# One copy of x per core in its own token order, and the first low-part matmuls moved

## What was changed

Each core now gets x with its tokens rotated, so that its own 64 are the last, and the tokens before them stand ahead of them. The tables of distances, the masks and the spatial weights are made on the host in the same order. `xc` is no longer loaded: ScalarE makes it, for each of the eight tiles of x, from the last 128 columns, times the gain. The second set of squares and sums is gone; the sums of the own tokens come from the last 64 columns of the first set. The low part of the first chunk is made in four parts and its matmuls stand between those of the high parts. Among VectorE's instructions the second chunk's split moves ahead of x_lo of tiles 5 to 7.

```diff
@@ sync engine @@
             load(2)
-            sp.dma_start(XC[:, :, :], xcT).then_inc(xc_loaded, 16)
             sp.dma_start(CST[:, 0:NCOL], cst[:, 0:NCOL]).then_inc(cst_loaded, 16)
@@ ScalarE, for k in range(KT) @@
-                act.activation(XSQ[:, k, :], XRAW[:, k, :], ACT.Square).then_inc(xsq_ready, 1)
+                act.activation(XSQ[:, k, :], XRAW[:, k, :], ACT.Square)
+                act.activation(XC[:, k, :], XRAW[:, k, T - P:T], ACT.Copy, scale=GMIX[:, k:k + 1]).then_inc(xsq_ready, 1)
                 if k == 4:
                     high(1)
-            act.wait_ge(xc_loaded, 16)
-            act.activation(XCSQ[:, :, :], XC[:, :, :], ACT.Square).then_inc(xcsq_ready, 1)
@@ VectorE @@
             for k in range(KT):
+                if k < 4:
+                    cols = slice(k * T, (k + 1) * T)
+                    if k < 3:
+                        dve.wait_ge(first_hi, k + 1)
+                    else:
+                        dve.wait_ge(hi_ready, 1)
+                    dve.tensor_tensor(slots[SLOT[0]][1][:, cols], raw(0)[:, cols], WH[:, 0, cols].bitcast(F32),
+                                      ALU.subtract).then_inc(first_lo if k < 3 else lo_ready, 1)
                 dve.wait_ge(xhi_ready, k + 1)
                 dve.wait_ge(xsq_ready, k + 1)
                 dve.scalar_tensor_tensor(XL[:, k, :], ...).then_inc(xlo_ready, 1)
                 if k == 4:
-                    lower(0)
-            lower(1)
+                    lower(1)
...
-            dve.wait_ge(xcsq_ready, 1)
-            dve.tensor_tensor(XC[:, :, :], XC[:, :, :], by_k(GMIX, KT, P), ALU.mult).then_inc(xc_ready, 1)
-            step(dve.tensor_tensor(XCSQ[:, 0:4, :], XCSQ[:, 0:4, :], XCSQ[:, 4:8, :], ALU.add))
-            step(dve.tensor_tensor(XCSQ[:, 0:2, :], XCSQ[:, 0:2, :], XCSQ[:, 2:4, :], ALU.add))
-            dve.tensor_tensor(SSC[:, 0:P], XCSQ[:, 0, :], XCSQ[:, 1, :], ALU.add)
-            dve.tensor_tensor(SSC[:, P:192], XCSQ[:, 0, OWN:P], XCSQ[:, 1, OWN:P], ALU.add).then_inc(xsum_ready, 1)
@@ TensorE, keys, for half in range(2), for u in range(4) @@
                     for j in range(4):
                         pe.matmul(dst[j][:, :], w[:, u * T + j * P:u * T + (j + 1) * P], XH[:, k, :], start=k == 0, stop=False)
+                    if half == 0:
+                        if u < 3:
+                            pe.wait_ge(first_lo, u + 1)
+                        else:
+                            pe.wait_ge(lo_ready, 1)
+                        for j in range(4):
+                            pe.matmul(dst[j][:, :], low(i)[:, u * T + j * P:u * T + (j + 1) * P], XH[:, k, :], start=False,
+                                      stop=False)
                     for v in [u - 1] * (u > 0) + [u] * (u == 3):
                         pe.wait_ge(xlo_ready, 4 * half + v + 1)
                         ...
-                w = low_of(i)
-                for u in range(4):
+                if half == 1:
+                    w = low_of(i)
+                    for u in range(4):
                         ...
-            pe.wait_ge(xsum_ready, 2)
+            pe.wait_ge(xsum_ready, 1)
...
-            pe.matmul(bank[:, 4:5], SSC[:, OWN:192], ONES[:, 0:1], start=True, stop=True)
-            pe.matmul(bank[:, 5:6], SSC[:, 0:P], ONES[:, 0:1], start=True, stop=True).then_inc(rs_summed, 1)
+            for e in range(2):
+                ins = pe.matmul(bank[e * OWN:(e + 1) * OWN, 4:5], RS[:, T - OWN:T], ONES[:, 0:1], start=True, stop=True)
+            ins.then_inc(rs_summed, 1)
@@ host, for each core c @@
+        before = OWN * (CORES - 1 - c)
+        order = (np.arange(T) - before) % T
+        xT = x[order].T
...
-        dist = t - np.arange(T)[None]
+        dist = t - order[None]
```

More of the change, by code:

```diff
@@ L103, with build @@
 SPLIT = [C["keys"], C["keys"] + 1, C["vals"], C["mk0"], C["mk1"], C["mv"], C["mv"] + 1]
-def build(nc, w0, wst, x0T, xT, xcT, xo, memT, cst, rows, end, out):
+def build(nc, w0, wst, x0T, xT, xo, memT, cst, rows, end, out):
     import concourse.bass as bass
@@ L164, in build @@
         RSM = at("rs_mem", o, [P, MEM]); o += MEM
-        SSC = at("ss_chunk", o, [P, 192]); o += 192
         U = at("u", o, [P, 4 * OWN]); o += 4 * OWN
@@ L199, in build @@
         a0 = o
-        XCSQ = at("xc_sq", o, [P, KT, P])
         KS = at("k_slc", o, [P, T]); o += T
@@ L270, in build @@
         x_loaded = [sem(f"x_loaded{m}") for m in range(len(XPART))]
-        cst_loaded, xc_loaded = sem("cst_loaded"), sem("xc_loaded")
+        cst_loaded = sem("cst_loaded")
         mem_loaded, h_loaded, rows_loaded = sem("mem_loaded"), sem("h_loaded"), sem("rows_loaded")
@@ L276, in build @@
         chunk_used = sem("chunk_used")
-        first_hi, hi_ready, lo_ready = sem("first_hi"), sem("hi_ready"), sem("lo_ready")
+        first_hi, hi_ready, first_lo, lo_ready = sem("first_hi"), sem("hi_ready"), sem("first_lo"), sem("lo_ready")
         zeros_ready = sem("zeros_ready")
@@ L280, in build @@
         xsq_ready, xsum_ready = sem("xsq_ready"), sem("xsum_ready")
-        xc_ready, xcsq_ready = sem("xc_ready"), sem("xcsq_ready")
         blocks_padded = sem("blocks_padded")
@@ L419, in _ @@
             pool.wait_ge(rt_read, 1)
-            step(root(RT[:, 0:6]))
+            step(root(RT[:, 0:5]))
             pool.tensor_scalar(RT[:, 7:8], RT[:, 4:5], 0.5, None, ALU.mult).then_inc(rt_ready, 1)
@@ L467, in _ @@
                     act.activation(WH[:, 0, cols], raw(0)[:, cols], ACT.Copy).then_inc(first_hi if k < 3 else hi_ready, 1)
-                act.activation(XSQ[:, k, :], XRAW[:, k, :], ACT.Square).then_inc(xsq_ready, 1)
+                act.activation(XSQ[:, k, :], XRAW[:, k, :], ACT.Square)
+                act.activation(XC[:, k, :], XRAW[:, k, T - P:T], ACT.Copy, scale=GMIX[:, k:k + 1]).then_inc(xsq_ready, 1)
                 if k == 4:
                     high(1)
-            act.wait_ge(xc_loaded, 16)
-            act.activation(XCSQ[:, :, :], XC[:, :, :], ACT.Square).then_inc(xcsq_ready, 1)
             high(C["vals"])
             act.wait_ge(rs_summed, 1)
-            act.activation(RT[:, 0:6], turn("rs_tok")[:, 0:6], ACT.Copy, bias=EPS).then_inc(rt_read, 1)
+            act.activation(RT[:, 0:5], turn("rs_tok")[:, 0:5], ACT.Copy, bias=EPS).then_inc(rt_read, 1)
             act.wait_ge(rs_spread, 1)
@@ L537, in _ @@
                     act.wait_ge(chunk_used, C["v"] + 2)
-                    act.activation(VZ[:, 0, :], lin("v")[:, :], ACT.Copy, scale=RT[:, 5:6])
-                    act.activation(VZ[:, 1, :], lin("v")[:, :], ACT.Square, scale=RT[:, 5:6]).then_inc(v_sq, 1)
+                    act.activation(VZ[:, 0, :], lin("v")[:, :], ACT.Copy, scale=RT[:, 3:4])
+                    act.activation(VZ[:, 1, :], lin("v")[:, :], ACT.Square, scale=RT[:, 3:4]).then_inc(v_sq, 1)
                 if t == 4:
@@ L981, in _ @@
                         for j in range(4):
-                            pe.matmul(dst[j][:, :], w[:, v * T + j * P:v * T + (j + 1) * P], XL[:, 4 * half + v, :], start=False,
-                                      stop=False)
-                w = low_of(i)
-                for u in range(4):
[L986 to L989, removed]
+                            ins = pe.matmul(dst[j][:, :], w[:, v * T + j * P:v * T + (j + 1) * P], XL[:, 4 * half + v, :],
+                                            start=False, stop=False)
+                if half == 1:
+                    w = low_of(i)
+                    for u in range(4):
+                        k = 4 * half + u
+                        for j in range(4):
+                            ins = pe.matmul(dst[j][:, :], w[:, u * T + j * P:u * T + (j + 1) * P], XH[:, k, :], start=False,
+                                            stop=k == KT - 1)
                 ins.then_inc(chunk_used, 1)
-            pe.wait_ge(xsum_ready, 2)
+            pe.wait_ge(xsum_ready, 1)
             bank = new_turn("rs_tok")
@@ L1013, in _ @@
             ins.then_inc(chunk_used, 1)
-            pe.wait_ge(xc_ready, 1)
+            pe.wait_ge(xsq_ready, KT)
             bank = new_turn("gate")
@@ L1369, in by_position @@
         return by_tile(v)[:, KPERM]
-    xT, memT = features(x), features(mem)
-    head = np.zeros((P, HEAD), x.dtype)
-    head[:, 0:KT] = by_tile(f["norm_mix"][0])
-    x0T = np.concatenate([head, xT[:, 0, :]], axis=1)
-    xT = np.ascontiguousarray(x.T[P:])
+    memT = features(mem)
+    lead = np.zeros((P, HEAD), x.dtype)
+    lead[:, 0:KT] = by_tile(f["norm_mix"][0])
     w0 = np.ascontiguousarray(wst[0].reshape(P, 4, T).transpose(1, 0, 2).reshape(4 * P, T))
@@ L1383 @@
         own = np.arange(OWN * c, OWN * (c + 1))
-        other = np.arange(OWN * (c ^ 1), OWN * ((c ^ 1) + 1))
-        chunk = np.concatenate([other, own])
+        before = OWN * (CORES - 1 - c)
+        order = (np.arange(T) - before) % T
+        xT = x[order].T
         cst = np.zeros((P, NCOL), x.dtype)
@@ L1410 @@
         col("fold", p % OWN == np.arange(P)[None] % OWN)
```

(15 more changed lines are left out.)

## The computation

```python
xn = rmsnorm(h, norm_mix[l])                      # h: 512 x 1024
proj = xn @ w_in[l]
q, kvc, kvs, kvw, uv, g_raw = jnp.split(proj, SPLITS, axis=-1)
k_cmp = compress(kvc[:, :, 0], ...)               # blocks of 32 tokens, stride 16
o_nsa = nsa_attention(q, k_cmp, v_cmp, k_slc, v_slc, k_win, v_win, nsa_gates)
u, v = jnp.split(jax.nn.gelu(uv), 2, axis=-1)
o_sgu = chunked_sgu(u, v, ...)                    # chunks of 128 tokens, lower triangle
mixed = mg[:, :, 0] * (o_nsa @ w_proj_a[l]) + mg[:, :, 1] * (o_sgu @ w_proj_b[l])
h = h + mixed @ w_out[l]
...                                               # cross-attention into 256 tokens, SwiGLU, final norm
```

## Where the time went without the edit

| what | value |
|---|---|
| median of 3 executions | 245.35 us (244.15 to 245.58) |
| the profiled execution | 245.56 us |
| its span on the slowest core (3) | 243.8 us |
| spans of the eight cores | 241.9, 240.4, 243.2, 243.8, 239.3, 239.6, 240.8, 239.5 us |
| mean granted TensorE clock, cores 0 to 3 / 4 to 7 | 0.907 / 0.936 |
| TensorE busy (core 3) | 231.6 us, 95% |
| VectorE, ScalarE, GpSimd busy | 77.6, 70.1, 10.4 us |
| moved by DMA | 76.58 MB, mean 314 GB/s |

### One profiled run, no edit

One profiled execution on the slowest core, in us unless ns is written; L12 is line 12 of the kernel. 1 busy time (PEld: TensorE's weight loads), 2 busy tenths in 40 slices (PEclk: granted clock), 3 DMA queues, 4 the chain that ended last, 5 costly groups with the idle time before them and its releaser, 6 DMA issues.

```text
span 243.8 us, 3216 instructions; the slowest of 8 cores (239.3 to 243.8 us)
## 1 busy us (share of the span) xinstructions
PE 231.6 (95%) x1316; PEld 129.0 (53%) x1316; DVE 77.6 (32%) x169; ACT 70.1 (29%) x134; POOL 10.4 (4%) x24
## 2 busy tenths in 40 slices
PE   8779999999999999999979999889999999999992
PEld 8648889955643444557636977633323323533320
DVE  1266953500527659563092231020101101100001
ACT  5677201062153557344421312220110110120002
POOL 2000404000000101000000000000000000000000
PEclk9988889988898999999998888999888888889989
DMA  5999999999999999999999999579999999999971
GB/s 147 305 333 330 341 341 337 321 343 337 323 325 354 335 339 336 335 313 345 336 343 351 335 348 331 203 226 327 300 335 328 352 335 347 331 347 339 295 278 43
DMA packets 12516, 76.58 MB, mean 314 GB/s; under 512 B 1363, under 2 KB 1620, under 8 KB 4054
## 3 DMA queue, kind: packets, MB, share of 16 engines
q1 hardware_dynamic: 12358, 76.25, 94.0%
q10 hardware_dynamic: 144, 0.13, 0.2%
HBM read 76.12 MB, written 0.26 MB: 313 GB/s over the span
## 4 chain that ended last, share of the span: by engine, by line
PE 59%; issue 30%; DMA 4%; DVE 2%; SPq 1%; ACT 1%; POOL 1%; POOLq 0%; DVEq 0%; ACTq 0%
PE lin L933 20%; DMA x_raw<-xT 4%; PE lin L1032 3%; PE lin L1057 3%; PE heads L1216 3%; PE score L1057 2%; PE score L1216 2%; PE lin L1011 2%; PE score L1076 2%; PE turn L1084 2%; PE score L988 2%; PE lin L1046 2%; PE heads L1095 2%; PE turn L988 2%; PE turn L946 1%
## 5 line engine op out<-in xcount | busy, mean ns | idle before, releaser
L933 PE MATMUL lin<-w_raw,h_turned 128*64 128x512 f32 (+1 forms) x224 | 49.8, 602 | 0.2 <-issue 0.2
L933 PEld LDWEIGHTS lin<-w_raw,h_turned 128*64 128x64 f32 x224 | 17.0, 150 | 27.6 <-issue 25.4
L933 PE MATMUL lin<-w_raw,xc 128*64 128x512 f32 x96 | 24.7, 651 | 0.0
L933 PE MATMUL lin<-w_raw,hidden 128*64 128x512 f32 x72 | 17.6, 641 | 0.0
L881 DVE SCALAR_TENSOR_TENSOR ffn_tanh<-ffn_tanh,turn 128x256 f32<-128x256 f32 (+1 forms) x6 | 2.4, 400 | 43.7 <-ACT ffn_tanh L614 43.7
L644 DVE TENSOR_TENSOR w_lo<-w_raw,w_hi 128x2048 fp32r<-128x2048 f32 x7 | 16.0, 2286 | 0.9 <-ACT w_hi L458 0.9
L448 ACT ACTIVATE tok<-lin,rq 128x512 f32<-128x512 f32 (+1 forms) x7 | 4.4, 628 | 36.3 <-PE lin L933 28.3
L458 ACT ACTIVATE w_hi<-w_raw 128x2048 fp32r<-128x2048 f32 x6 | 11.5, 1911 | 7.8 <-PE lin L1057 5.7
L933 PEld LDWEIGHTS lin<-w_raw,xc 128*64 128x64 f32 x96 | 6.4, 146 | 10.9 <-issue 10.9
L933 PEld LDWEIGHTS lin<-w_raw,hidden 128*64 128x64 f32 x72 | 5.3, 145 | 11.3 <-issue 10.2
L649 DVE SCALAR_TENSOR_TENSOR x_lo<-x_raw,x_hi 128x512 fp32r<-128x512 f32 x8 | 6.0, 752 | 14.2 <-ACT x_sq L468 14.2
(11 more groups left out here) (245 smaller groups left out, 388.0 us busy)
## 6 DMA issues: line engine op xcount, KB each, us to landing
w_raw<-wst SPq DMA_DIRECT2D x65, 1024.0 KB, 16.1
w_raw<-wst SPq DMA_DIRECT2D x4, 512.0 KB, 25.5
w_raw<-w SPq DMA_DIRECT2D x4, 256.0 KB, 6.3
x_raw<-xT SPq DMA_DIRECT2D x2, 512.0 KB, 10.6
mem_raw<-memT SPq DMA_DIRECT2D x1, 1024.0 KB, 9.9
cst<-cst SPq DMA_DIRECT2D x1, 848.0 KB, 17.4
x_raw<-xT SPq DMA_DIRECT2D x3, 256.0 KB, 6.0
xc<-xcT SPq DMA_DIRECT2D x1, 512.0 KB, 15.3
```

Source lines behind the costliest of these rows:

```text
L933: ins = pe.matmul(dst[s * OWN:(s + 1) * OWN, 0:width], x, w[:, (2 * u + s) * width:(2 * u + s + 1) * width], start=first and u == 0, stop= ...
```

## Expected

TensorE was taken to set the pace to about 150 us, with loads binding as well near the end. Of a 3.8 us lead the slowest core keeps 3.0: 245.35 - 3.0 = 242.4 us, range 240.6 to 245.0.

## On the chip

The kernel now needs 1.1% less time.

| what | before | after |
|---|---|---|
| median of 4 executions | 245.44 us | 242.73 us |
| ratio, with its 95% interval | | 0.989 (0.985 to 0.994) |
| the profiled execution | 245.56 us | 242.81 us |
| its slowest core's span | 243.8 us (core 3) | 241.0 us (core 2) |
| mean granted clock, cores 0 to 3 / 4 to 7 | 0.907 / 0.936 | 0.901 / 0.926 |

A forecast was written before the change was run, and what follows sets the result against it.

The forecast's parts named there:

- TensorE's lead: From the second chunk's start on, TensorE should be about 3.8 us ahead, unless the clock takes some back.
- the end of the first half: TensorE's matmuls on the first chunk, low part now in the gaps between arrivals, should end near 17.5 us.
- The forecast start of 18.19 us for the second chunk: Second chunk's high part is ready at 16.28 + 1.91 = 18.19 us; TensorE's second half should then start about 3.8 us sooner.
- the start without the change: Before the change, TensorE spends 17.95 to 22.0 us on the first chunk's low part; the second chunk waits until then.
- The copy on ScalarE: One further 128-column copy per x tile, estimated at 0.25 us from the 0.61 us of the 512-column square.
- the last x_lo: Second half's last x_lo moves behind the second chunk's split, to about 23.6 us, before TensorE reaches it near 25.5.
- The loads as the second bound: Near the end loads bind too; removing 512 KB saves 1.5 us, and core 4 hardly has more to give.
- Core 3 can take the whole lead: Core 3, the slowest, can take all 3.8 us: its limit is 4.4 us of slot waits + 1.5 us of load.
- the slowest core gains 3.0 us: Most likely end-to-end gain on the slowest core, part of the 3.8 us being lost to clock and loads.
- Core 2, which I had placed between core 3 and core 4: Core 2, span 243.2 us: how much it has to give was put between cores 3 and 4, without a number.
- The way to the other side: TensorE, denied early idle time, gets a lower clock after 35 us: 246.5 us; slower by over 1% given 0.06.

## Review

### Why the prediction was right in size, and which of its steps missed

The measured cause: the low part's matmuls of the first weight chunk now run, in four parts, in gaps in which TensorE had waited for x and weights. On the slowest core of before that put TensorE 3.0 us ahead at the end of the keys (the sums of squares start at 31.87 and not 34.87 us). The slower cores, granted a mean clock of about 0.90, are bound by TensorE, so they keep the lead: on cores 0 to 3 it was 2.3 us on average at the sums of squares, and their spans fell by 2.3 us on average. Nothing was separated on this first chip; the halves of the change were, on three others.

- On the fourth chip, cores with a mean clock of 0.90 took 240.6 us with the parts (and 1 in place of 18 opening matmuls on a constant), 244.4 us without the parts and with dummy matmuls in the same gaps, and 243.7 us before the change.
- On the second chip the loads were slower (327 to 331 GB/s on core 0 from 60 to 110 us; 334 to 340 on the third and fourth) and kept pace with TensorE. There the parts alone brought cores of 0.90 1.3 us (244.0 against 245.3).
- The removed load of 512 KB brought such cores nothing: with the load gone but without the parts they took 245.4 us on the second chip, against 245.3 before.

One limit remains. On the first chip the clock of such cores went up and down over the whole span; on the others the traces show it falling for good once, after 110 us. The mean is the same, the course is not.

- **TensorE's lead, forecast as 3.8 us.** The mechanism was right, the size off: 3.0 us on core 3. The step that missed is the end of the first half, put at 17.5 us: it came at about 19.3. I had counted arrivals as the bound, but after the change TensorE itself is. It does not wait from its first matmul on x at 7.32 us on, and a pair of matmuls that took 0.46 us at 10 us takes 0.53 at the granted clock of 0.81 from 14 us on. So its start counts in full: the sums of squares come 24.5 to 24.7 us after it on every core. On core 3 it was 0.85 us later than before, because the opening matmuls on a constant took 3.86 and not 3.02 us. The forecast start of 18.19 us for the second chunk was 19.26, and the start without the change, counted as 22.0, was 22.27.
- **The copy on ScalarE, estimated at 0.25 us.** It took 0.39 us. It cost nothing: the last x_lo, forecast for 23.6 us, ended at 23.8, and TensorE asked for it at 26.6.
- **The loads as the second bound.** Right. Core 4 was 2.7 us ahead at 145 us and ended no sooner, its waits for weights growing from 2.7 to 4.8 us. At full clock, on the third chip, the kernel without the parts and the whole change both have cores of 236.8 us against 238.9 before: there only the load counts, 2.1 us, which was estimated at 1.5. With 2 MB less to load, cores of full clock fell to 235.9 us on the second chip, from 241.5 in the kernel without the parts.
- **Core 3 can take the whole lead, and the slowest core gains 3.0 us.** Core 3 gained 4.3 us, more than its lead of 3.0 at the keys, and ceased to be the slowest. The rest came with the clock: at the scores against the memory tokens its lead was 4.2 us, and the clock granted from 35 to 60 us was 0.92, before 0.89. Core 2, which I had placed between core 3 and core 4, was 1.3 us ahead at the sums of squares, gained 2.2 in all and now sets the time. The slowest span fell by 2.8 us and the time by 2.7, where 3.0 was forecast. That the sum came so close is in part luck: the lead was too large, core 3 got about 1 us more from the clock (an estimate, 4.2 less 3.0 us), and the core that now sets the time had not been sized.
- **The way to the other side, a lower clock.** As a whole it did not happen in the comparison (mean clock 0.907 and 0.936 before, 0.901 and 0.926 after), but on single cores it did. Core 1 was 1.4 us ahead at the sums of squares and 0.2 us at the scores against the memory tokens, with a clock of 0.82 and not 0.91 from 45 to 60 us. Cores 6 and 7 ran at 1.00 from 14 to 24 us before the change and at 0.81 after it. Whether the change did this is not shown by one execution each. On the third chip it happened in full, and larger than I put it (246.5 us): the changed kernel took 255.1 us beside 242.3 before, with pairs of cores at a mean below 0.885 in 5 of 5 executions (at 0.81 from about 14 to 170 us in the trace). Without the parts the kernel had no such pair in 10 and took 240.6 us; with the parts alone it had one in 4 of 5; the kernel before had one in 2 of 13. So on that chip the parts bring it in nearly every execution. On the second and fourth chips the kernel before had such a pair in 14 of 14 and took 260.9 and 258.0 us, the variants with the parts in 3 of 16, and those without them in 2 of 8. There every variant fell less often than the kernel before, with or without the parts. Filling the gaps with dummy matmuls brought no such fall in 4 executions on the fourth chip. Why a pair falls stays open.

The 0.81 has its like in the Trainium skill, "TensorE: Matmul & The Clock Gate", Part 1, which puts a die's clock at 13/16 (0.8125) once three of its cores run dense matmuls. By that rule a low clock is to be expected in a kernel that keeps eight TensorEs busy, and the level agrees with the traces. Its extent does not: on the third chip cores 2 and 3 stood at 0.81 while cores 0 and 1 of the same die stood at 1.00. The measurement decides, and the unit here is a pair. The loads, at 327 to 340 GB/s from 60 to 110 us, lie under the 358 GB/s that the Trainium skill, "DMA: Bandwidth & Descriptors", Specifications, states as a core's share of the memory.

### What to carry to other kernels

Moving work into the gaps of an engine at the start pays in full where that engine ends the core's work, and nothing where the loads do; ask it for each core, since the granted clock differs between cores and decides which it is. A lead at the start comes back as waits for weights where the loads bind, so look there before counting it. A change of one per cent in a kernel that keeps all TensorEs busy should be measured on more than one chip, and compared core by core at equal clock. Equal means the course and not only the mean: the clock alone moved this kernel by 5%, and a low clock costs most where TensorE has no time to spare. Once an engine has no gaps left, whatever delays its first instruction delays the whole stage.

### What was not expected of the hardware

- The same kernel, before the change, took 245.4, 260.9, 242.3 and 258.0 us on four chips. Cores of full clock took 238.4 to 244.4 us on the last three; an execution takes some 2 us more than its slowest core, and most of the rest is the clock's.
- The mean granted clock went by pairs of cores, though the two of a pair can differ for some microseconds (0.74 and 0.97 on cores 0 and 1 from 19 to 24 us, before the change). A pair whose clock fell at about 14 us came back at about 170 us with TensorE still at work, for a mean of 0.875 and a span of 252 us in the changed kernel; one that fell after 110 us stayed low to the end, for a mean of 0.90 where it fell between 110 and 125 us. In the kernel before, cores of 0.875 took 11.5 and 12.2 us more than cores of 0.90 on the two chips that had both, for a mean clock that differs by 0.025. The traces of the third chip suggest why, though no run isolates it. A fall after 110 us meets TensorE where it has time to spare: at full clock it is busy for 39.72 of the 55 us from 180 to 235. A fall from 14 to 170 us meets it where it has none (50.00 of 50 us from 60 to 110). The weight slots then come free late, the loads stand at a share of 0.68 from 160 to 170 us, and after that they run at 1.00 to 235 us and nearly bind TensorE (51.97 of 55 us busy).
